# The end of a first pass: a buffer of its own for the seventh tile, a later clearing on GpSimd, later copies of two sums

**Profiler page.** The page is one execution under the profiler, slowest core; times in us unless marked ns, Lnnn a source line. Parts: engine busy times, 40 slices in busy tenths (PEclk is TensorE's granted clock), DMA queues, the critical chain, the costliest instruction groups (busy, mean ns, idle before and its releaser), DMA issues.

```text
span 1172.5 us, 17088 instructions
## 1 busy us (share of the span) xinstructions
PE 1154.2 (98%) x5888; PEld 980.8 (84%) x5888; DVE 920.8 (79%) x998; ACT 625.7 (53%) x911; POOL 183.1 (16%) x171
## 2 busy tenths in 40 slices
PE   5999999999999999999999999999999999999998
PEld 5888788888887888888888888888888788888887
DVE  6899897998989989888885547888885446777766
ACT  4444565665654556555554445555554445555442
POOL 0000140225320221122120001122120001221200
PEclk9999999999999999999999999999999999999999
DMA  9999999999999967988866578798775666776552
GB/s 370 397 401 402 399 365 331 370 404 390 336 402 398 397 170 221 250 226 252 233 221 245 180 232 231 210 259 234 210 235 199 213 198 185 194 194 180 194 200 72
DMA packets 260953, 316.66 MB, mean 270 GB/s; under 512 B 6328, under 2 KB 187264, under 8 KB 251944
## 3 DMA queue, kind: packets, MB, share of 16 engines
q1 hardware_dynamic: 259488, 312.50, 79.8%
q0 software_dynamic: 944, 3.34, 0.9%
q10 hardware_dynamic: 474, 0.21, 0.1%
HBM read 313.90 MB, written 2.12 MB: 270 GB/s over the span
## 4 chain that ended last, share of the span: by engine, by line
PE 96%; DMA 3%; DVE 1%; SPq 1%; ACT 0%; issue 0%; DVEq 0%
PE ps L1503 27%; PE ps L1509 14%; PE ps L1543 9%; PE ps L1545 9%; PE ps L1544 9%; PE ps L1614 7%; PE ps L1615 7%; PE ps L1617 7%; DMA m<-in_l_w_mod_dram 3%; PE ps L1622 1%; SPq L419 0%; PE ps L1649 0%; PE ps L1829 0%; PE ps L1739 0%; PE ps L1561 0%; PE ps L1559 0%
## 5 line engine op out<-in xcount | busy, mean ns | idle before, releaser
L1122 DVE TENSOR_TENSOR w_lo<-raw,w_hi 128x1024 fp32r<-128x1024 f32 x384 | 472.4, 1234 | 157.1 <-ACT w_hi L682 155.9
L682 ACT ACTIVATE w_hi<-raw 128x1024 fp32r<-128x1024 f32 x384 | 405.9, 1058 | 346.3 <-PE ps L1545 155.1
L1503 PE MATMUL ps<-hm,w_hi 128*128 128x512 f32 x1406 | 338.8, 391 | 0.2 <-DVE hm L1407 0.2
L1503 PEld LDWEIGHTS ps<-hm,w_hi 128*128 128x128 f32 x1406 | 257.3, 188 | 49.0 <-DVE hm L1407 0.4
L1509 PEld LDWEIGHTS ps<-hm,w_lo 128*128 128x128 f32 x1408 | 182.7, 191 | 8.2
L1509 PE MATMUL ps<-hm,w_lo 128*128 128x256 f32 x1408 | 185.3, 283 | 0.0
L1614 PE MATMUL ps<-w_hi,hm 128*128 128x512 f32 x380 | 150.3, 396 | 0.4 <-ACT hm L726 0.4
L1615 PE MATMUL ps<-w_lo,hm 128*128 128x512 f32 x380 | 148.2, 390 | 0.0
L1617 PE MATMUL ps<-w_hi,hm 128*128 128x512 f32 x352 | 137.3, 390 | 0.0
L1543 PE MATMUL ps<-w_hi,act_hi 128*128 128x512 f32 x344 | 134.0, 390 | 0.0
L1545 PE MATMUL ps<-w_hi,act_lo 128*128 128x512 f32 x344 | 133.9, 389 | 0.0
(11 more groups left out here) (199 smaller groups left out, 1129.0 us busy)
## 6 DMA issues: line engine op xcount, KB each, us to landing
raw<-in_l_w_up_dram SPq DMA_DIRECT2D x88, 1024.0 KB, 5.8
raw<-in_l_w_in_dram SPq DMA_DIRECT2D x96, 512.0 KB, 12.2
mod_raw<-in_l_w_mod_dram SPq DMA_DIRECT2D x48, 1024.0 KB, 8.1
raw<-in_l_w_down_dram SPq DMA_DIRECT2D x44, 1024.0 KB, 5.1
m<-in_l_w_mod_dram SPq DMA_DIRECT2D x32, 640.0 KB, 14.3
raw<-in_l_w_out_dram SPq DMA_DIRECT2D x16, 1024.0 KB, 11.3
m<-in_l_w_mod_dram SPq DMA_DIRECT2D x15, 768.0 KB, 12.9
mod_third<-in_l_w_mod_dram SPq DMA_DIRECT2D x8, 1024.0 KB, 8.1
```

Source lines behind the costliest of these rows:

```text
L682: nc.scalar.activation(w_hi[:, v % 4, :], raw_half(v), ACT.Copy).then_inc(w_hi_made, 1)
L1122: nc.vector.tensor_tensor(w_lo[:, v % 4, :], raw_half(v), w_hi[:, v % 4, :].bitcast(f32), ALU.subtract)\
L1503: return mm(ps[:, 4 + w % 4, :], w_hi[:, v % 4, j * P:(j + 1) * P], both, start=(k == 0), stop=stop, skip_group_check=True)
```

**Old kernel.**

| what | value |
|---|---|
| time, median of 3 | 1174.66 us (1174.23 to 1174.68) |
| the profiled execution | 1174.24 us, span 1172.5 us |
| PE busy | 1154.2 us (98%) |
| DVE, ACT, POOL busy | 920.8 us (79%), 625.7 us (53%), 183.1 us (16%) |
| the chain that ended last | PE 96%, DMA 3%, DVE 1% |
| PE busy in the stretch 145 to 150 us | 4.33 of 5.00 us; granted clock 1.00 |
| PE busy in the stretches 150 to 170 us | 5.00 of each 5.00 us; granted clock 1.00 |
| DVE's scaling of one tile (L1177) | 1.00 us for tile 6 (from 146.25 us), 0.40 to 0.41 us for tiles 7 to 15 |

**Task.**

```python
sh1, sc1, g1, sh2, sc2, g2 = split(silu(c) @ w_mod + b_mod, 6)   # w_mod (2048, 12288)
hm = rms_norm(x) * (1 + sc1) + sh1                               # (256, 2048)
proj = hm @ w_in                                                 # w_in (2048, 6160)
q, k, v, o, g = split(proj)                                      # g: 16 columns of gates
y = mlstm(q, k, v, o, g) @ w_out
x = x + g1 * y
x = x + g2 * conv_ffn(rms_norm(x) * (1 + sc2) + sh2)
```

**Patch.** DVE writes tile 6's full value to a buffer of its own, `hm_next`, so that it no longer has to wait until ACT has read the old one. GpSimd's fourth clearing, and with it the load and the split of the gate columns that stand behind it in its program, waits until ten tiles of `hm` are made. The copy of the last tile's shift is issued after tiles 6 and 7 are rounded; the semaphore counts follow.

```diff
+        hm_next = place("hm_next", [P, SEQ], 119 * KB)
...
             pool.wait_ge(colsum_done, 4)
+            pool.wait_ge(hm_made, K_FIRST + 4)
             clear_acc(3)
             pool.dma_start(wg_raw[:], w_in[:, COL_G:COL_G + 2 * H].rearrange("(k p) n -> p k n", p=P))\
                 .then_inc(wg_in, 16)
...
             def later_scale_shift(n, count, bank, out, plus_one):
+                scale_shift(n, count, turned(bank, GROUP, 3),
+                            out[:, K_FIRST:KT - 1].rearrange("p (j b) -> p j b", j=3), plus_one)
+
+            def last_scale_shift(n, count, bank, out, plus_one):
                 last_tile = 2 * P + 3 * 32
                 scale_shift(n, count, ps[:, bank, last_tile:last_tile + 1], out[:, KT - 1:KT], plus_one)
-                scale_shift(n, count, turned(bank, GROUP, 3),
-                            out[:, K_FIRST:KT - 1].rearrange("p (j b) -> p j b", j=3), plus_one)
...
                     later_scale_shift(1, 4, 1, shift_p, False)
-                    act.wait_ge(sc_made, 6)
+                    act.wait_ge(sc_made, 5)
                     modulate_hi(0, K_FIRST, K_FIRST + 2)
+                    last_scale_shift(1, 4, 1, shift_p, False)
...
                 if p == 28:
                     later_scale_shift(0, 3, 2, scale_p, True)
+                    last_scale_shift(0, 3, 2, scale_p, True)
...
             for p in range(V_PASS1):
                 if p == V_PASS1 - 1:
-                    dve.wait_ge(sc_made, 6)
-                    modulate_lo(0, K_FIRST, K_FIRST + 2)
+                    dve.wait_ge(sc_made, 5)
+                    nc.vector.tensor_scalar(hm_next[:], xnT[:, K_FIRST, :], scale_p[:, K_FIRST:K_FIRST + 1],
+                                            shift_p[:, K_FIRST:K_FIRST + 1], ALU.mult, ALU.add)\
+                             .then_inc(hm_scaled, 1)
+                    dve.wait_ge(hm_scaled, K_FIRST + 1)
+                    dve.wait_ge(hm_hi_made, K_FIRST + 1)
+                    nc.vector.tensor_tensor(hm_lo[:, K_FIRST, :], hm_next[:], hm_hi[:, K_FIRST, :].bitcast(f32),
+                                            ALU.subtract).then_inc(hm_made, 1)
+                    modulate_lo(0, K_FIRST + 1, K_FIRST + 2)
                 split_lo(p + 3)
                 if 1 <= p <= 2 * KT:
                     add_m1(p - 1)
                 if p == V_PASS1 - 1:
+                    dve.wait_ge(sc_made, 6)
                     modulate_lo(0, K_FIRST + 2, K_FIRST + 4)
```

**Forecast.** The prediction took TensorE, busy for 98% of the span, to bound the kernel. From 1174.7 us it took 0.2 for the boundary and added 6 for the pause and 1 for the clock: 1181.4 us, range 1177.5 to 1183.5 us.

**Outcome.** The kernel now needs 0.58% more time.

The changed kernel takes 1180.93 us (median of 6, 1180.69 to 1181.78), against 1174.35 us before in the same runs: 6.6 us more, a ratio of 1.0058 (95% interval 1.0047 to 1.0068).

What follows compares the result with a forecast made beforehand.

Steps and rivals of the forecast that it cites:

- The boundary would give 0.1 to 0.3 us: End of the first pass, tile 6: TensorE's starts lose about 1.2 us; only 0.1 to 0.3 us of gain lasts.
- The clearing would move by 5.2 us: GpSimd's held clearing moves from 145.30 to about 150.5 us; the gate columns' split starts at 161.3 instead of 156.04 us.
- The split would end at 175.6 us: Gate columns' split on GpSimd: sixteen operations fitted between VectorE's, the last at about 175.6 us; TensorE needs it at 169.5 us.
- the forecast's rival: Split of the gate columns at 0.29 us an operation, done by 166 us: 1173.5 us; no separate chance given.
- TensorE would stand for 6 us: Ahead of the gates TensorE waits 6 us for the split; nothing later gives that back, since it never waits.
- 1 us for the lowered clock: Behind TensorE's pause: 1 us added as an estimate; an earlier pause gave clock 0.74 over 5 us, a 1.3 us loss.

**Why the prediction was right.**

The forecast was 1181.4 us, 6.7 us more than before; 1180.93 us was measured, 6.6 us more. (Its printed terms, 1174.7 - 0.2 + 6 + 1, add up to 1181.5 us; the 0.1 us changes nothing.) The main cause is the one it named. In GpSimd's program the load and the split of the gate columns stand behind the clearing. The new wait moved the clearing from 145.3 to 150.4 us and the other two with it, the last piece of `wg` came at 175.2 us, and TensorE, which started its last matmul ahead of the gates at 169.31 us and would have gone on 0.23 us later, had nothing in flight for 5.56 us. The kernel before with the wait alone put in took 1182.10 us in place of 1174.24 us; the changed kernel with the wait taken out took 1173.53 us, and with the clearing held but the load issued ahead of it 1173.42 us. So the wait makes the loss, and it does so through the load that stands behind it: a clearing as late as in the changed kernel costs nothing.

Step by step:

- *The boundary would give 0.1 to 0.3 us: most of the 1.2 us that TensorE's starts lose at tile 6 goes away, but little of it lasts.* It gave 0.07 us, from TensorE's last sums of the shift to the gates, in the changed kernel with the load issued ahead of the held clearing (26.52 us against 26.59 us). Of the 1.2 us, about half went away at tile 6: the wait for the rest (0.32 us) is gone, the wait for the rounded half stays (0.30 us, before 0.35 us). The reason given for the small gain held: four tiles on TensorE then stood 0.36 us for the rounded tile 10, because ScalarE works without a gap and has no less to do. All waits of TensorE for tiles 6 to 15 come to 0.66 us, before 0.67 us.
- *The clearing would move by 5.2 us, and the split with it, from 156.04 to 161.3 us.* The clearing moved by 5.1 us, the split to 160.74 us; the columns landed 7.6 us after their issue (8.1 us before).
- *The split would end at 175.6 us.* It ended at 175.2 us. It was timed by fitting its sixteen operations between VectorE's, and that is what the trace shows: 0.2 to 0.25 us each where VectorE is idle or between two operations, 1.1 to 1.3 us beside a split of weights (1.2 us), 2.27 us beside an accumulation (2.35 us). With 0.29 us for each it would have ended at 166 us, ahead of the gates, and the kernel would have gained; that was the forecast's rival, and it falls.
- *TensorE would stand for 6 us, and nothing would give that back.* It began the gates 5.7 us later than the 169.54 us at which it would have gone on. The second pair of gate matmuls starts 7.24 us later than before, and the last matmul of the kernel, almost 1000 us behind it, 7.23 us later: the waits of TensorE behind the gates are the same two before and after (0.4 and 0.2 us), and none got shorter.
- *1 us for the lowered clock* was too little: it cost 1.7 us. The granted clock was 0.69 in the 5 us of the pause and 0.63 in the 5 us behind it, a mix of the two levels of 1.2 and 2.4 GHz, and the eight matmuls behind the pause took about 0.63 us in place of 0.39 us and started 0.43 us apart in place of 0.23 us, 0.2 us each. With matmuls on constants in the pause the clock stayed at 1.00 and the kernel was 5.0 us slower than before, not 6.6. The estimate came from one stretch of 5 us early in the kernel (0.74, 1.3 us) and was rounded down; the stretch behind that one, at 0.92, adds 0.4 us and would have made it 1.7 us.
- Not foreseen: 0.7 us comes back behind the last matmul, 3.7 us to the end of the span in place of 4.4. So the mechanism was right, but that the sum came out within 0.5 us was luck: 0.7 us too little for the clock and 0.7 us of the end not seen cancel, and beside them stand 0.3 us too much for the wait and 0.1 us too much gain at the boundary.

The Trainium skill, page "SBUF — State Buffer", section "Who interferes with whom", says that a VectorE instruction with two inputs in SBUF contends with a GpSimd instruction that reads SBUF, and not with one that only writes it. The traces agree on both: the small operations of the split, which read, end with VectorE's (2.27 us beside 2.35 us), while VectorE's split of weights, with two inputs, took its 1.22 us beside the clearing from 150.43 us, which only writes:

```profile
150.21 1.22 DVE L1128 TENSOR_TENSOR w_lo<-raw,w_hi 128x1024 fp32r<-128x1024 f32 x1
```

VectorE's scaling of a tile, with one input, is another case; it did wait for the clearing, as told at the end.

**What to carry to other kernels.**

Before an operation in an engine's program is held back, read what stands behind it in that program: here the cost lay in a load and sixteen small operations that nobody meant to move, with 2 us of slack. With the load ahead of the new wait, the same delay of the clearing was free here. And a wait removed at one tile is only worth something if the engine that feeds the next tiles also gets ahead; here ScalarE did not, and of the 0.6 us taken away at tile 6 0.07 us was left. Try each part of such a change alone, too: tile 6's rest came in time with the held clearing and the old buffer, and came late with the new buffer and the early clearing.

**What the runs showed of the hardware that was not expected.**

VectorE's scaling of one tile (128x256, one input) takes 0.41 us alone, and beside GpSimd's clearing it did not end before the clearing did. It took 0.51 us when it began 0.37 us before the clearing's end (the wait alone, in the kernel before), 1.00 us when it began 0.85 us before that end (the kernel before), and 1.77 us when it began 0.18 us after the start of the clearing of 1.80 us (the wait taken out of the changed kernel); each time it ended 0.14 to 0.15 us behind the clearing. Begun 0.17 us before the clearing's end, in the changed kernel, it lost nothing (0.41 us). So the own buffer without the held clearing started the scaling earlier and ended it no earlier than with the old buffer.

The end of the kernel varies with an edit 1000 us ahead of it. From the last matmul to the end of the span it takes 4.4 us in the two profiled kernels without the boundary parts (the own buffer and the later copies), and 3.6 to 3.7 us in the four with them, while the matmuls, VectorE's last sums and the issue of the last stores lie alike. In the issues of the last 9 us, the two stores of 128 KB land after 2.3 us in the kernel before, and after 1.9 us in the changed kernel:

```profile
out_dram<-x SPq DMA_DIRECT2D x2, 128.0 KB, 2.3
```

```profile
out_dram<-x SPq DMA_DIRECT2D x2, 128.0 KB, 1.9
```

In each of the six one packet of an instruction load, on the same queue, falls into the last 5 us. In the two kernels with the longer end it comes about 2 us before the end, amid the last two stores, and the last packets of these stores come 3.5 us after the last matmul. In the four others it comes 4.7 to 4.8 us before the end, ahead of these stores, and their last packets come 2.7 us after the last matmul. So the packet meets the last stores where they land late, and only there. That it delays them, and why it comes at another time, no run tried; the cause stays open. It does matter for reading small gains: the changed kernel with the wait taken out beats the kernel before by 0.7 us, and with the load issued ahead of the clearing by 0.8 us, and of this less than 0.1 us comes from the work that was changed.
